# Gated attention levels: exponents on GpSimd, scores for the query half of the columns, two heads' products alternating over the row groups

**Profile.** The page is one execution under the profiler, slowest core; times in us unless marked ns, Lnnn a source line. Parts: engine busy times, 40 slices in busy tenths (PEclk is TensorE's granted clock), DMA queues, the critical chain, the costliest instruction groups (busy, mean ns, idle before and its releaser), DMA issues.

```text
span 2472.6 us, 25315 instructions
## 1 busy us (share of the span) xinstructions
PE 2258.5 (91%) x10600; PEld 1773.6 (72%) x10600; DVE 1417.0 (57%) x1316; ACT 1095.2 (44%) x1048; POOL 0.2 (0%) x4
## 2 busy tenths in 40 slices
PE   5998889799999979968699998999999999899997
PEld 2764675378887849736587877888878787788785
DVE  1415763342223253483598875656969787565596
ACT  1423311242222253052476764445757676354573
POOL 0000000000000000000000000000000000000000
PEclk9998878899999989988799999999999999999999
DMA  8121331323222233201197984665969798466593
GB/s 344 57 102 52 137 137 68 142 97 102 98 90 85 85 147 126 80 23 73 48 395 301 375 339 155 221 221 212 385 263 394 295 381 334 156 219 226 206 386 136
DMA packets 67034, 475.65 MB, mean 192 GB/s; under 512 B 7232, under 2 KB 8384, under 8 KB 9920
## 3 DMA queue, kind: packets, MB, share of 16 engines
q1 hardware_dynamic: 65840, 471.45, 50.1%
q10 hardware_dynamic: 1040, 2.10, 0.2%
HBM read 472.47 MB, written 1.05 MB: 192 GB/s over the span
## 4 chain that ended last, share of the span: by engine, by line
PE 83%; DVE 10%; ACT 3%; issue 2%; DMA 1%; DVEq 0%; SPq 0%; ACTq 0%
PE PS L573 80%; PE PS L837 2%; PE PS L977 1%; DMA X<-x_dram 1%; DVE RST L1549 1%; DVE W_LO L1878 1%; DVE AREA L1743 1%; DVE STAT L1661 1%; ACT W_HI L1146 1%; DVE AREA L1585 1%; ACT H L1187 1%; DVE X L1590 0%; DVE AREA L1670 0%; DVE AREA L1668 0%; PE PS L746 0%
## 5 line engine op out<-in xcount | busy, mean ns | idle before, releaser
L1878 DVE TENSOR_TENSOR W_LO<-RAW,W_HI 128x2048 fp32r<-128x2048 f32 x336 | 765.4, 2292 | 209.4 <-ACT W_HI L1146 203.5
L1146 ACT ACTIVATE W_HI<-RAW 128x2048 fp32r<-128x2048 f32 x336 | 639.0, 1914 | 238.3 <-PE PS L573 232.8
L573 PE MATMUL PS<-W_HI,XH 128*128 128x512 f32 x1120 | 446.7, 399 | 28.0 <-issue 19.2
L573 PE MATMUL PS<-W_LO,XH 128*128 128x512 f32 x1120 | 440.0, 393 | 1.6 <-issue 1.6
L573 PE MATMUL PS<-AREA_R 128*128 128x512 f32 (+2 forms) x960 | 351.1, 366 | 20.1 <-DVE H_R L1569 19.2
L573 PE MATMUL PS<-W_HI,XL 128*128 128x512 f32 x896 | 352.7, 394 | 0.0
L573 PE MATMUL PS<-H_R,AREA_R 128*128 128x512 f32 (+2 forms) x760 | 291.7, 384 | 0.0
L1576 DVE TENSOR_TENSOR W_LO<-RAW,AREA_R 128x2048 fp32r<-128x2048 f32 (+2 forms) x54 | 121.1, 2248 | 256.3 <-ACT AREA_R L1204 256.2
L573 PEld LDWEIGHTS PS<-W_HI,XH 128*128 128x128 f32 x1120 | 212.5, 190 | 76.0 <-issue 22.0
L573 PE MATMUL PS<-AREA 64*128 64x128 f32 (+6 forms) x1264 | 216.7, 372 | 32.3 <-issue 12.4
L573 PEld LDWEIGHTS PS<-W_LO,XH 128*128 128x128 f32 x1120 | 212.6, 190 | 42.7
(11 more groups left out here) (198 smaller groups left out, 2123.8 us busy)
## 6 DMA issues: line engine op xcount, KB each, us to landing
RAW<-stream_dram SPq DMA_DIRECT2D x444, 1024.0 KB, 5.1
X<-x_dram ACTq DMA_DIRECT2D x1, 2048.0 KB, 29.4
CONST<-const_dram SPq DMA_DIRECT2D x1, 1633.0 KB, 12.6
RAW<-stream_dram SPq DMA_DIRECT2D x2, 768.0 KB, 9.2
out_dram<-X SPq DMA_DIRECT2D x1, 1024.0 KB, 4.5
PARAM<-param_dram SPq DMA_DIRECT2D x1, 882.5 KB, 4.6
RAW<-stream_dram SPq DMA_DIRECT2D x1, 512.0 KB, 3.8
RAW<-stream_dram SPq DMA_DIRECT2D x1, 128.0 KB, 2.2
```

What stands on the lines that cost most here:

```text
L573: return nc.tensor.matmul(out, lhsT, rhs, start=start, stop=stop)
L1146: nc.scalar.activation(high_part(g, 0, PIECE), slot(n_pre + g), ACT.Copy).then_inc(sem("hi_made"), 1)
L1878: V_.tensor_tensor(low_part(g, 0, PIECE), slot(n_pre + g), high_part(g, 0, PIECE).bitcast(f32), ALU.subtract).then_inc(sem("lo_made"), 1)
```

**Starting point.**

| | us |
|---|---|
| median of three runs | 2482.84 |
| the three runs | 2477.96, 2483.38, 2482.84 |
| the profiled execution, its own time | 2474.47 |
| its span | 2472.6 |
| TensorE busy | 2258.5 (91%) |
| VectorE busy | 1417.0 (57%) |
| ScalarE busy | 1095.2 (44%) |
| GpSimd busy | 0.2 (0%), 4 instructions |

**Computes.**

```python
def step(state, inp):
    qc, kc, vc, lac = inp
    cum = jnp.cumsum(lac, axis=1)
    o_inter = jnp.einsum('bchk,bhkv->bchv', qc * jnp.exp(cum), state)
    rel = cum[:, :, None] - cum[:, None, :]
    decay = jnp.exp(jnp.where(mask, rel, -jnp.inf))
    att = jnp.einsum('bthk,btshk,bshk->bths', qc, decay, kc)
    o_intra = jnp.einsum('bths,bshv->bthv', att, vc)
```

**Change tried.** GpSimd computes the exponents of all levels, waiting for `decayed_keys` (the first two levels) or for the level two before; VectorE no longer does. TensorE's products take only the query half of each tile's columns (64 of 128) as the moving operand, and the products of the two heads of a pair, which lie in partitions 0 to 63 and 64 to 127, alternate. The masked copies read the 64 columns of each tile that were made.

```diff
@@ -790,12 +790,26 @@
                         i = nc.tensor.transpose(b[:, 128 * k:128 * k + 128],
                                                 AA[:, d, T * k + 128 * t:T * k + 128 * t + 128], IDENT)
                     done(i, ("kT", d, t))
+            def level_pairs(d, lv):
+
+                a, m = AA[:, lv % 2, :], LEVELS[lv]
+                for p in range(2):
+                    names = [("att", (d, lv), 2 * p + j) for j in range(2)]
+                    bs = [claim(name) for name in names]
+                    for t in range(TT):
+                        c = slice(T * p + 128 * t, T * p + 128 * t + 128)
+                        ins = []
+                        for j in range(2):
+                            x = a[64 * j:64 * j + 64, c]
+                            ins.append(mm(bs[j][:, 64 * t:64 * t + 64], x,
+                                          x.rearrange("p (b u m) -> p b u m", u=2, m=m)[:, :, 1 - d, :], True, True))
+                    for i, name in zip(ins, names):
+                        done(i, name)
+
             for d in range(2):
                 for lv in range(6):
                     pe.wait_ge(sem("level_ready"), 6 * d + lv + 1)
-                    for h in range(GLA_H):
-                        a = AA[:, lv % 2, :]
-                        pairs(("att", (d, lv), h), a, a)
+                    level_pairs(d, lv)
                     if 6 * d + lv in MOD_LEVELS:
                         mod(MOD_LEVELS[6 * d + lv])
 
@@ -1507,6 +1521,27 @@
             root(PS[:, 0, 0:256], D)
 
 
+        @block.gpsimd
+        def _(pool):
+            for d in range(2):
+                for k in range(2):
+                    wait_drained(pool, ("cum", d, k))
+            for n in range(12):
+                d, m = n // 6, LEVELS[n % 6]
+                cum = A_[:, m0 + 1024 * d:m0 + 1024 * d + 1024].rearrange("p (b u m) -> p b u m", u=2, m=m)
+                ex = EX[:, n % 2, :].rearrange("p (b u m) -> p b u m", u=2, m=m)
+                nb = 2 * T // (2 * m)
+                ref = (cum[:, :, 0, m - 1:m] if d == 0 else cum[:, :, 1, 0:1]).to_broadcast([128, nb, m])
+                qh = 1 - d
+                if n < 2:
+                    pool.wait_ge(sem("decayed_keys"), n + 1)
+                else:
+                    pool.wait_ge(sem("level_ready"), n - 1)
+                nc.gpsimd.tensor_tensor(ex[:, :, qh, :], cum[:, :, qh, :], ref, ALU.subtract)
+                nc.gpsimd.tensor_tensor(ex[:, :, 1 - qh, :], ref, cum[:, :, 1 - qh, :],
+                                        ALU.subtract).then_inc(sem("level_exponents"), 1)
+
+
         @block.vector
         def _(dve):
             count = {}
@@ -1710,16 +1745,6 @@
 
 
 
-            def exponents(n):
-                d, m = n // 6, LEVELS[n % 6]
-                cum = A_[:, m0 + 1024 * d:m0 + 1024 * d + 1024].rearrange("p (b u m) -> p b u m", u=2, m=m)
-                ex = EX[:, n % 2, :].rearrange("p (b u m) -> p b u m", u=2, m=m)
-                nb = 2 * T // (2 * m)
-                ref = (cum[:, :, 0, m - 1:m] if d == 0 else cum[:, :, 1, 0:1]).to_broadcast([128, nb, m])
-                qh = 1 - d
-                V_.tensor_tensor(ex[:, :, qh, :], cum[:, :, qh, :], ref, ALU.subtract)
-                do(V_.tensor_tensor(ex[:, :, 1 - qh, :], ref, cum[:, :, 1 - qh, :], ALU.subtract), "level_exponents")
-
             def decayed(n):
                 d, m = n // 6, LEVELS[n % 6]
                 qh = 1 - d
@@ -1736,26 +1761,25 @@
                                     blocks(A_[:, 1024:2048])[:, :, 1 - qh, :], ALU.mult), "level_ready")
 
             def add_scores(n):
+                m, qh = LEVELS[n % 6], 1 - n // 6
+                nb = 64 // m
                 mask = C[:, CONST["masks"][0] + 128 * n:CONST["masks"][0] + 128 * n + 128].bitcast(u32)
+                mask = mask.rearrange("p (b u m) -> p b u m", u=2, m=m)[:, :, qh, :].unsqueeze(1)
                 for h in range(GLA_H):
                     name = ("att", (n // 6, n % 6), h)
                     wait_written(dve, name)
-                    drained_by(V_.copy_predicated(ATT[:, h, :].rearrange("p (c t) -> p c t", t=128),
-                                                  mask.unsqueeze(1).to_broadcast([128, TT, 128]),
-                                                  bank(name).rearrange("p (c t) -> p c t", t=128)), name)
+                    drained_by(V_.copy_predicated(
+                        ATT[:, h, :].rearrange("p (t b u m) -> p t b u m", u=2, m=m, b=nb)[:, :, :, qh, :],
+                        mask.to_broadcast([128, TT, nb, m]),
+                        bank(name)[:, 0:256].rearrange("p (t b m) -> p t b m", m=m, b=nb)), name)
                 for h in range(GLA_H):
                     wait_drained(dve, ("att", (n // 6, n % 6), h))
 
-            exponents(0)
-            mod(5)
-            exponents(1)
-            mod(6)
+            mod(5, 6)
             decayed(0)
             for n in range(12):
                 if n + 1 < 12:
                     decayed(n + 1)
-                if n + 2 < 12:
-                    exponents(n + 2)
                 add_scores(n)
                 if n in MOD_LEVELS:
                     mod(MOD_LEVELS[n] - 1)
```

**Effect.** The kernel needs nearly the same time, 0.32% less.

| | before | after |
|---|---|---|
| median of 20 runs, us | 2480.77 | 2474.45 |
| lowest to highest, us | 2476.38 to 2488.61 | 2467.72 to 2480.46 |
| ratio, 95% interval | | 0.9968, [0.9958, 0.9977] |
| the profiled execution, own time / span, us | 2474.47 / 2472.6 | 2477.28 / 2475.4 |

The kernel became faster by 0.32%, about 8 us by the ratio and 6.3 by the medians, where 2464 us had been predicted (19 us less). So the traces are read for what happens in the levels, and the medians for the time.

The account below looks back on a forecast made before the run. VectorE was taken to bound the levels, with TensorE near behind. At about 4.0 us a level after the change, 1.6 us times 12 saves 19 us, less little, giving 2464 us, range 2452 to 2476.

Parts of the forecast that it names:

- VectorE bounds the levels: Twelve levels at 5.61 us, 67 us in all; VectorE loses 1.33 us of subtractions and 1.2 of copies, leaving about 3.0.
- About half of each copy goes: VectorE's masked copies, 2.57 us a level, lose about half, estimated at 1.2 us.
- TensorE comes next: TensorE's products plus a modulation piece about every second level need 3.2 to 4.6 us a level; about 4.0 expected.
- the slower bound: If loading 128 columns of weights sets TensorE's pace, two levels with a modulation piece need 9.2 us, 4.6 a level.
- Half the columns and the alternation may take a level to 1.4 us: TensorE's 32 records of a level fall from 2.82 us to 1.4; two levels with a modulation piece need 6.4 us.
- GpSimd does not bind: Exponents cost 1.4 to 2.8 us a level; the two-level loop through GpSimd, exponential and products takes about 5.5 us.
- The rival that VectorE's products and GpSimd's subtractions shut each other out: If the two exclude each other, a level needs 2.8 + 1.33 = 4.1 us; no chance of its own stated.
- What is saved should reach the end: The states wait for the last copies, so the levels' saving, 19 us less little, should reach the kernel's end.

**Why the prediction was right in direction and wrong in size.**

The main cause of the small gain: with half the moving columns TensorE's clock stood at its lower level (0.50, or 1.2 GHz) for much more of the levels, and in the alternating order the narrower products gave TensorE almost nothing in return. With everything of the change but the full 128 columns moved, the kernel took 2461.28 us, a ratio to before of 0.9903 [0.9880, 0.9925], against 0.9968 [0.9958, 0.9977] for the change. In the profiles that variant's granted clock was 0.79 and then 0.85 in the levels, the changed kernel's 0.50 and 0.68. With the heads one after the other the same step from 128 to 64 columns took the kernel from 2467.58 us to 2491.20.

- **VectorE bounds the levels, at 5.6 us each or 67 us in all, and loses the exponents and part of the copies.** Right in the main; the twelve levels took 64.0 us before, 5.3 each. VectorE's busy time in 50 us of the levels fell from 46.4 to 32.6 us. With TensorE's products left as before and only VectorE relieved, the kernel took 2467.58 us, ratio to before 0.9932 [0.9910, 0.9953].
- **About half of each copy goes, 1.2 us a level.** Half right. Four copies of a level fell from 2.57 us to 1.44 where the columns picked lie in runs of 4 or more; at runs of 2 and 1 they took 2.44 and 2.46. All copies together fell from 31.4 us to 21.8, 0.8 a level.
- **TensorE comes next, at 3.2 to 4.6 us a level; 4.0 was expected.** This is the step that failed. The twelve levels took 61.6 us, from 277.65 to the end of the last copy at 339.2, so 5.1 us each, beyond the slower bound, and TensorE worked through them with no wait after the first. The bounds came from a level of 2.82 us, which stood at a granted clock of 1.00, and a modulation piece of 3.6 us, and were carried to the changed kernel as if its clock were given. It was not: at half clock two levels took 7.1 us and a piece 5.4, together 12.4 where 6.4 to 9.2 had been added up, and the untouched modulation products grew from 10.4 to 17.5 us in the levels. With 128 columns the levels took 44.3 us, 3.7 each, close to what had been expected of the narrow ones. That 2474.45 us still lies within the stated 2452 to 2476 is luck: in the profiles the levels shrank by 2.4 us, not by 19.
- **Half the columns and the alternation may take a level to 1.4 us.** Wrong. At full clock two levels' 64 records took 3.79 us with 64 columns and 3.84 with 128, about 1.9 us a level either way. The weights set the pace: with half of the weight columns loaded, a level fell from 3.55 to 1.98 us at half clock. The Trainium skill, "TensorE: Matmul & The Clock Gate", under LDWEIGHTS, has the time of a weight load go by its columns and not by its rows; that fall from 3.55 to 1.98 us agrees. The prediction held this as its slower bound, 2.82 us a level, which was too high at full clock, since alternating heads gained what the columns did not: two levels of full columns took 5.04 us one head after the other and 3.84 alternating. One head after the other, narrower products are quicker at the same clock (at 0.50, two levels in 8.36 us, where one level of 128 columns took 4.87), but the kernel that had them took 2491.20 us, ratio 1.0036 [1.0021, 1.0051], slower than before.
- **GpSimd does not bind.** Right. Undisturbed it took 1.04 us an operation, 2.0 a level (2.8 had been allowed at half VectorE's pace). The Trainium skill, "GPSIMD Engine Reference", section 3, has 1.96 times VectorE's time, on 2048 elements a partition; on the 512 here it is 1.5 times VectorE's 0.69 us, and the measurement decides. With the exponents back on VectorE the time was the same, 2474.22 us. The rival that VectorE's products and GpSimd's subtractions shut each other out, 4.1 us a level, did not bind either: they do where they meet (below), but with 128 columns a level took 3.7 us.
- **What is saved should reach the end.** Not quite. In the profiles the head outputs, which follow the levels, started earlier by 3.07 us (the change) and 20.4 us (128 columns), and of each 3.0 to 3.1 us were given back by the TensorE stretch behind the head outputs, which began earlier at half clock.

Why 64 columns keep the clock low is not settled. Products of 64 columns with half the weights, which follow each other at 62 ns instead of 111 at half clock, kept 0.79 and 0.78, and that kernel took 2461.25 us; contiguous instead of scattered columns did not help (2475.66 us). Where the change's 6 to 8 us arise is not shown either: in the two profiled executions nearly all of the 3.07 us was given back, and other executions had other clock histories. Whether the exponents could stay on VectorE with 128 alternating columns was not tried.

**What to carry to other kernels.**

Before cutting a matmul's moving columns, ask what sets its pace: where each product loads new weights, the columns may be free, and cutting them can cost the clock that all other products of the stretch run at (here 13 us, 2474.45 against 2461.28). A TensorE time read from a profile belongs to the granted clock beside it, and a change of TensorE's work can change that clock. Test the parts of a combined change alone: here relief of VectorE alone was worth 0.68% and the whole change 0.32%, and taking the narrowing out again brought it to 0.97%.

**What the runs showed of the hardware that was not expected.**

- Alternating the row groups (partitions 0 to 63 and 64 to 127) shortened fp32 products of 128 columns from 79 ns a record to 60 at full clock (5.04 and 3.84 us over 64 records).
- VectorE's products of 128x512 and GpSimd's subtractions slow each other where they overlap, in the changed kernel:

```profile
277.63 0.69 DVE L1758 TENSOR_TENSOR AREA<-AREA 128x512 f32<-128x512 f32 x1
...
277.68 1.65 POOL L1540 TENSOR_TENSOR AREA<-AREA 128x512 f32<-128x512 f32 x1 [2.67 <-DVE AREA L1760]
278.24 1.63 DVE L1760 TENSOR_TENSOR AREA<-AREA 128x512 f32<-128x512 f32 x1
...
284.24 1.04 POOL L1540 TENSOR_TENSOR AREA<-AREA 128x512 f32<-128x512 f32 x1 [1.23 <-DVE AREA L1760]
```

  Alone the VectorE product takes 0.69 us and the GpSimd operation 1.04. Here the product that came first kept its 0.69; the GpSimd operation, 0.05 us behind it, ended 1.0 us after that product's end, and the next product ended 0.5 us after GpSimd's. So the two that came later ran as if each had waited for the one ahead, and took about 1.6 us each. The Trainium skill, "SBUF — State Buffer", under "Who interferes with whom", has the two share a port pair as an exclusive lock, also for a VectorE operation with two SBUF inputs beside a GpSimd one that reads SBUF; the trace agrees (1.65 and 1.63 us). Once the first level had begun, TensorE waited for neither.
- A masked copy of 128x256 costs nearly as much as one of 128x512 when its runs are 2 or 1 columns long (0.61 us each against 0.64), and little more than half at runs of 4 or more (0.36).
